# Two-block kernel, attention stages: class-ordered copies moved from ScalarE and VectorE to GpSimd, with a new order of the steps

**Profiler page.** How to read it: one execution, slowest core, us unless ns; L and a number is a source line. 1 busy time by engine, 2 the same in 40 slices (tenths; PEclk the granted TensorE clock), 3 DMA queues, 4 the chain that set the end, 5 groups by cost and what they waited for, 6 DMA issues and landing times.

```text
span 2312.9 us, 30904 instructions
## 1 busy us (share of the span) xinstructions
PE 2296.9 (99%) x11190; PEld 1923.3 (83%) x11190; DVE 1245.3 (54%) x1831; ACT 931.4 (40%) x1476; POOL 820.6 (35%) x549
## 2 busy tenths in 40 slices
PE   9999999999999999999999999999999999999999
PEld 7888888888888888888888888888888888878887
DVE  6444773864444442236855434566666676642435
ACT  5422222343333331224344223477677766731112
POOL 4322222355555543332465455522122222223322
PEclk9999999999999999999999999999999999999999
DMA  4111222232222242222322232433343434353223
GB/s 168 64 46 37 92 91 91 87 141 83 84 85 87 89 161 97 91 82 101 136 78 73 96 115 87 164 110 110 105 123 109 118 93 126 99 193 127 100 109 119
DMA packets 93970, 240.99 MB, mean 104 GB/s; under 512 B 30928, under 2 KB 35504, under 8 KB 93744
## 3 DMA queue, kind: packets, MB, share of 16 engines
q1 hardware_dynamic: 77504, 183.50, 24.5%
q10 hardware_dynamic: 16368, 56.15, 6.1%
HBM read 179.18 MB, written 60.42 MB: 104 GB/s over the span
## 4 chain that ended last, share of the span: by engine, by line
PE 96%; DVE 2%; DMA 1%; issue 0%; ACT 0%; SPq 0%; DVEq 0%; ACTq 0%
PE dense L921 19%; PE dense L923 18%; PE dense L922 18%; PE dense L1113 9%; PE dense L1115 9%; PE dense L1114 9%; PE aux L1305 1%; PE aux L1261 1%; PE aux L1260 1%; PE aux L1312 1%; PE aux L1288 1%; PE aux L1285 1%; PE aux L1202 1%; PE aux L1281 1%; PE aux L1067 1%; PE aux L1300 0%
## 5 line engine op out<-in xcount | busy, mean ns | idle before, releaser
L793 POOL TENSOR_TENSOR w_lo<-w_raw,w_hi 128x512 fp32r<-128x512 f32 x246 | 380.4, 1567 | 1064.2 <-ACT w_hi L1422 1055.2
L921 PE MATMUL dense<-x_hi,w_hi 128*128 128x512 f32 x1424 | 568.3, 399 | 2.9 <-DVE x_lo L2072 2.9
L922 PE MATMUL dense<-x_lo,w_hi 128*128 128x512 f32 x1424 | 556.4, 391 | 0.0
L923 PE MATMUL dense<-x_hi,w_lo 128*128 128x512 f32 x1424 | 556.2, 391 | 0.0
L1422 ACT CAST w_hi<-w_raw 128x1024 fp32r<-128x1024 f32 x121 | 127.0, 1050 | 542.1 <-PE dense L923 527.6
L923 PEld LDWEIGHTS dense<-x_hi,w_lo 128*128 128x128 f32 x1424 | 267.7, 188 | 57.8
L849 POOL TENSOR_TENSOR w_lo<-w_sums,w_hi 128x512 fp32r<-128x512 f32 x144 | 230.1, 1607 | 229.1 <-ACT w_hi L1588 229.0
L921 PEld LDWEIGHTS dense<-x_hi,w_hi 128*128 128x128 f32 x1424 | 268.1, 188 | 51.9 <-DVE x_lo L2072 3.3
L922 PEld LDWEIGHTS dense<-x_lo,w_hi 128*128 128x128 f32 x1424 | 268.5, 189 | 45.5
L1113 PE MATMUL dense<-x_hi,w_hi 128*128 128x512 f32 x576 | 225.8, 392 | 1.1 <-DVE work L2404 0.9
L1115 PE MATMUL dense<-x_hi,w_lo 128*128 128x512 f32 x576 | 224.3, 389 | 0.0
(11 more groups left out here) (330 smaller groups left out, 3824.7 us busy)
## 6 DMA issues: line engine op xcount, KB each, us to landing
w_raw<-weights SPq DMA_DIRECT2D x163, 512.0 KB, 3.6
w_raw_b<-weights SPq DMA_DIRECT2D x34, 512.0 KB, 4.4
kept_qkv<-work ACTq DMA_DIRECT2D x24, 512.0 KB, 2.9
kept_m<-work ACTq DMA_DIRECT2D x22, 512.0 KB, 2.6
work<-kept_m SPq DMA_DIRECT2D x22, 512.0 KB, 3.3
residual<-xT SPq DMA_DIRECT2D x16, 512.0 KB, 6.7
kept_x<-residual ACTq DMA_DIRECT2D x16, 512.0 KB, 2.6
att_q<-kept_qkv SPq DMA_DIRECT2D x32, 256.0 KB, 5.2
```

The lines of the kernel that those rows point to most:

```text
L793: last = pool.tensor_tensor(WL[:, u.slot, at4], WR[:, u.slot, at4], WH[:, u.slot, at4].bitcast(f32), ALU.subtract)
L921: pe.matmul(dst, WH[:, u.slot, k], hi, start=(k == 0), stop=False)
L922: pe.matmul(dst, WH[:, u.slot, k], lo, start=False, stop=False)
L923: last = pe.matmul(dst, WL[:, u.slot, k], hi, start=False, stop=(k == nk - 1))
```

**Timings so far.**

- time, median of 3 (lowest, highest): 2315.44 us (2315.04, 2316.97)
- the profiled execution: time; span: 2315.04 us; 2312.9 us
- busy share of PE, PEld, DVE, ACT, POOL: 99%, 83%, 54%, 40%, 35%
- the chain that ended last, by engine: PE 96%, DVE 2%, DMA 1%
- granted TensorE clock, mean: 0.998
- one pair of the loop, 1727.5 to 1794 us: busy PE, DVE, ACT, POOL: 66.50, 46.02, 47.21, 16.02 of 66.50 us
- end of the attention, 1993 to 2031 us: busy PE: 35.12 of 38.00 us

**Reference program.**

```python
def dilated_attention(q, k, v):
    qh, kh, vh = heads(q), heads(k), heads(v)          # 16 heads of 64
    slopes = 2.0 ** (-8.0 * arange(1, N_HEADS + 1) / N_HEADS)
    outs = [dilated_pattern(qh, kh, vh, slopes, w, d)
            for (w, d) in ((128, 1), (512, 4), (2048, 16))]
    m_all = max over the patterns of m
    alphas = [l * exp(m - m_all) for (_, m, l) in outs]
    return sum(a * o) / sum(alphas)

# second_block
y_a = chunked_spatial_gating(gelu(a_u), gelu(a_v), ...) * silu(a_gate)
y_b = dilated_attention(q, k, v) * silu(b_gate)
g_a, g_b = split(sigmoid(gate_logits))
merged = g_a * (y_a @ w_proj_a) + g_b * (y_b @ w_proj_b)
x = rmsnorm(x + merged @ w_out)
```

**Patch.** Four things at once. (1) The class copies of the queries (QSC) and values (VTC) leave ScalarE, and the low class keys (KLC) leave VectorE; GpSimd makes all three, KLC now as a difference of the keys K2 and the high class keys KHC. What was a read in order and a write by class is now a read by class and a write in order, in the copy of KHC too, which stays on ScalarE. (2) The three order strings change: in even stages PE turns the probabilities later (t0 behind group 10 and not 8), scores come sooner, and in odd stages s1 to s3 and t1 move by one group. (3) The product of the mixed branch with its gate moves on GpSimd from stage 3 of a pair to stage 1, and its store with it. (4) The load of the next mixed tile comes before the next queries and keys, and at the end one wait for all stores stands ahead of the loads in place of one wait each.

```diff
 PE_STEPS = [
-    "//s0///s1///t0 t1//s2 o0 o1 t2/t3/s3///o2 o3 v0 v1",
-    "s4/s5/t0 s6/s7 s0//s1 t1/s2/s3/o0/t2 o1//t3////o2 o3 c0 c1",
+    "//s0//s1///s2///t0/s3 t1//o0 t2 t3 o1//o2 o3 v0 v1",
+    "s4/s5/t0 s6/s7 s0/s1/s2/s3 t1///o0 t2//o1/t3/o2/o3/c0 c1",
 ]
 ACT_STEPS = [
-    "c1 O x V Q e0 K p0 p1 e1 j6 j7 w p2 p3 a d e2 e3",
-    "a v0 v1 w O e4 p0 e5 e6 e7 e0 e1 p1 e2 e3 p2 k p3 q y c0 d",
+    "O c1 a d x K e0 w j6 p0 p1 j7 e1 e2 p2 p3 e3",
+    "w v0 v1 a O e4 e5 p0 e6 e7 e0 e1 p1 e2 e3 p2 q p3 y k c0 d",
 ]
 DVE_STEPS = [
-    "u0 c1 r0 u1 j0 j1 j2 j3 j4 j5 r1 O l0 l1 r2 n0 K l2 l3 r3 m n1 n2 n3",
-    "v0 v1 r4 r5 r6 r7 l0 r0 r1 O r2 r3 l1 m l2 k l3 b q c0",
+    "O c1 r0 u0 r1 u1 j0 j1 j2 r2 j3 j4 j5 l0 n0 l1 m r3 l2 l3 n1 n2 n3",
+    "v0 v1 r4 r5 r6 r7 r0 r1 l0 r2 r3 O l1 b l2 m l3 q k c0",
 ]
@@ SyncE, loop and end
-                load_qk(j + 1, 0, False)
-                swap_stats(Pair(0, j), 1)
-                load_mixed(j)
+                load_mixed(j)
+                load_qk(j + 1, 0, False)
+                swap_stats(Pair(0, j), 1)
...
+            sp.wait_ge(sp_ya, 16 * KT)
             sp.wait_ge(q_lo, 2 * HEADS)
...
-                sp.wait_ge(sp_ya, 16 * k + 16)
@@ GpSimd
+            def classes(pair, h):
+                pool.wait_ge(q_lo, pair.count(4, 2 * h + 1))
+                pool.wait_ge(k_hi, pair.count(4, 2 * h + 2))
+                pool.wait_ge(k_lo, pair.count(4, 2 * h + 1))
+                pool.tensor_tensor(class_rows(KLC[:]), by_class(K2[:]), class_rows(KHC[:]).bitcast(f32), ALU.subtract
+                                   ).then_inc(k_lo, 1)
+                pool.tensor_copy(class_rows(QSC[:]), by_class(QS[:, HALF:S]).bitcast(f32)).then_inc(q_lo, 1)
+
             def stage(pair, m, before=None, done=None, head=True):
                 if before:
                     split(pair.unit(m).plus(1))
-                if m == 1 and done:
-                    gate_y(done[0])
-                if m == 3:
+                if m % 2 == 0:
+                    classes(pair, m // 2)
+                if m == 1:
+                    pool.wait_ge(vt_step, pair.count(5, 2))
+                    pool.wait_ge(sp_t[0], pair.count(16, 16 * 12))
+                    if done:
+                        gate_y(done[0])
+                    pool.tensor_copy(class_rows(VTC[:]), by_class(VT[:])).then_inc(vt_step, 1)
                     pool.wait_ge(evac, pair.unit(0).count(1))
                     pool.wait_ge(mx_in, pair.count(16, 16))
                     pool.tensor_tensor(MXL[:], MXL[:], AG[:], ALU.mult).then_inc(ya_up, 1)
@@ TensorE: waits of the value transposes
-                    pe.wait_ge(vt_step, pair.count(5, 1))      (v_transposes)
+                    pe.wait_ge(vt_step, pair.count(5, 3))      (v_class_transposes)
@@ ScalarE
-                act.copy(to_classes(KHC[:]), in_turn(KH[:].bitcast(f32))).then_inc(k_hi, 1)
-            def class_queries(pair, h):
-                act.wait_ge(q_lo, pair.count(4, 2 * h + 1))
-                act.copy(to_classes(QSC[:]), in_turn(QS[:, HALF:S].bitcast(f32))).then_inc(q_lo, 1)
-            def class_values(pair):
-                act.wait_ge(v_in, pair.count(16, 16))
-                act.wait_ge(sp_t[0], pair.count(16, 16 * 12))
-                act.copy(to_classes(VTC[:]), in_turn(VT[:])).then_inc(vt_step, 1)
+                act.copy(KHC[:].rearrange("p (r a) -> p r a", r=4), by_class(KH[:]).bitcast(f32)).then_inc(k_hi, 1)
...
-                if m == 2:                                     (store of MXL)
+                if m == 1:
                     act.wait_ge(ya_up, pair.count(1, 1))
                     act.dma_start(d_ya[pair.index()], MXL[:]).then_inc(sp_ya, 16)
@@ VectorE
-            def class_keys(pair, h):
-                dve.wait_ge(k_lo, pair.count(4, 2 * h + 1))
-                if h or pair.reg is not None or pair.off:
-                    dve.wait_ge(s_ready, pair.count(24, 12 * h))
-                dve.tensor_copy(to_classes(KLC[:]), in_turn(KL[:].bitcast(f32))).then_inc(k_lo, 1)
```

More of the change, by code:

```diff
@@ L364, in by_class @@
             return t.rearrange("p (a r) -> p r a", r=4)
[L366 to L372, removed]
         def class_rows(t):
@@ L1219, in v_transposes @@
                     pe.wait_ge(v_in, pair.count(16, 16))
-                    pe.wait_ge(vt_step, pair.count(5, 1))
                 for b in range(4):
@@ L1228, in v_class_transposes @@
                 if q == 0:
+                    pe.wait_ge(vt_step, pair.count(5, 3))
                     pe.wait_ge(ttr, pair.count(24, steps_before(1) + 8))
@@ L1906, in store @@
             def store(pair, m):
-                if m >= 2:
+                if m == 1:
+                    act.wait_ge(ya_up, pair.count(1, 1))
+                    act.dma_start(d_ya[pair.index()], MXL[:]).then_inc(sp_ya, 16)
+                elif m >= 2:
                     act.wait_ge(evac, pair.unit(m).count(1))
                     act.dma_start((d_ga, d_gb)[m - 2][pair.index()], GAB[:, m - 2]).then_inc(sp_t[m - 2], 16)
-                if m == 2:
-                    act.wait_ge(ya_up, pair.count(1, 1))
-                    act.dma_start(d_ya[pair.index()], MXL[:]).then_inc(sp_ya, 16)
             def gated_hi(k):
@@ L1946, in stage @@
                         class_keys(pair, m // 2)
[L1947 to L1950, removed]
                     elif kind == "j":
@@ L1965, in stage @@
                             act.wait_ge(pv, pair.count(16, 0))
-                        act.wait_ge(vt_step, pair.count(5, n + (2 if kind == "v" else 4)))
+                        act.wait_ge(vt_step, pair.count(5, n + (1 if kind == "v" else 4)))
                         act.copy((VHL if kind == "v" else VCL)[:, :, 4 * n:4 * n + 4, 0:DH].rearrange("p h b d -> p b h d"),
@@ L2698, in stage @@
                         head_k(*after(pair, m))
-                    elif kind == "K":
-                        class_keys(pair, m // 2)
                     elif kind == "m":
```

**After the run.** Change in run time: +1.1%.

The changed kernel takes 2341.1 us (median of 4, 2339.67 to 2344.15) against 2315.24 us for the kernel before (4 runs): ratio 1.0113, 95% interval 1.0096 to 1.0131. It is slower by 25.9 us; 2314.1 us was forecast.

The account below looks back on a forecast made before the run. The prediction took TensorE to set the time in the attention loop. From 2315.4 us it took 0.9 us at the attention's end and 0.4 us in the first pair, giving 2314.1 us, between 2309.0 and 2318.0.

Parts of the forecast that it names:

- TensorE bounds the loop: Attention loop: TensorE is busy all 66.50 us of a pair, so seven of eight pairs should keep their 66.4 us.
- Work taken off ScalarE and VectorE and given to GpSimd is off the path: Each pair: 4.3 us off ScalarE, 2.5 us off VectorE, perhaps 10 us onto GpSimd, none of it on the path.
- The danger is GpSimd being late with the class values: Odd stage: GpSimd's value copy, estimated at 2.5 us, ends 1.2 us before TensorE turns the values.
- The strongest slower case of the prediction: GpSimd's by-class reads at half rate: copy 5 us, TensorE waits 1.3 us in 8 pairs, about 2326 us; slower 0.12.
- The end of the attention shrinks by 0.9 us: End of the attention: last scores one group sooner, so joint statistics and TensorE's next input come about 0.9 us sooner.
- the first pair by 0.4 us: First pair of the attention loop: a few tenths may go, entered in the sum as 0.4 us.

**Why the prediction was wrong.**

The forecast was 2314.1 us, 1.3 us less than before, and the changed kernel took 2341.1 us. The main cause: GpSimd's long instructions now run at the very time when VectorE has instructions that work from SBUF to SBUF, or on two SBUF inputs, queued in front of results that TensorE needs at once. Such an instruction ends only after the GpSimd instruction beside it, and TensorE waits behind it. In one even stage of the changed kernel three scalings that took 0.88 us undisturbed took 5.30 us, one behind each of three GpSimd instructions in a row (low weights, 2.59 us for two, and low class keys, 2.95 us), and TensorE then waited 1.13 us for the low part behind them. Letting GpSimd make the class keys and queries a few microseconds later, with nothing else touched, took the kernel from 2341.1 to 2325.2 us. Moving the product of the mixed branch back to its old stage on top of that, with its store and load, gave 2319.5 us, and the new order alone stood at 2318.5 us against 2314.6 us before.

Step by step:

- *TensorE bounds the loop, with 66.4 us a pair, and no matmul is added.* Right as a reading of the kernel before. In the changed kernel the round grew to 70.1 us, and every wait of TensorE that the loop shows is for VectorE.
- *Work taken off ScalarE and VectorE and given to GpSimd is off the path as long as results are in time.* This is the step that failed. It counted busy time for each engine by itself: GpSimd 16 of 66.5 us, VectorE 46. It priced VectorE's part as 2.5 us less a pair. VectorE in fact lost 2.5 us of copies a pair and grew by about 11 us in the rest, because late scaling, bias and low keys were held up by GpSimd: 371 to 850 ns, 1276 to 2166 ns, 1226 to 2193 ns on average, and the first early scaling 287 to 1418 ns.
- *The danger is GpSimd being late with the class values.* The margin came out as forecast, partly by luck: the copy ended 1.2 us before TensorE turned the values (1737.54 against 1738.73 us). The gate product in front of it ended 4.2 us before that turn, where 3.7 us were forecast, and the copy then took 3.07 us and not 2.5. With the old order, where no bias met it, it ran at 2.05 us. TensorE never waited for GpSimd in the loop; the price was paid by the engine beside it. The strongest slower case of the prediction, a late copy and 2326 us, had the sign but not the mechanism, and was 15 us short.
- *The end of the attention shrinks by 0.9 us, and the first pair by 0.4 us.* The wait for the next input shrank from 2.9 to 0.7 us, but the wait for the late probabilities grew from 1.7 to 2.7 us, and new waits for low parts and low keys make up 2.2 us, so TensorE waited 5.6 us there and not 4.6. With the new order alone the two waits went to 1.9 and 2.7 us: what the input gained the late probabilities lost. From its first score to the first turn of the class values the first pair took 0.7 us longer in the changed kernel, where a gain was forecast.
- *Nothing was said of what the new order does to VectorE.* Before, all six late scalings of a stage ran at 1730.75 us, 4.6 us behind the start of the value turns, and GpSimd's low weights began 7 us later. After, the last three of them stand behind the third score reduction, and ScalarE makes the high weights early, so GpSimd begins within 0.4 us of the fourth and goes straight on with the class keys. That is why neither half costs much alone. The new order alone cost 3.9 us. The moved work with the old order cost nothing that can be measured (2314.2 against 2314.6 us), although VectorE was held up for some 38 us there too: the held instructions had slack. About 22.5 of the 25.9 us are the meeting of the two.

In the kernel before, the late scalings are over (1732.42 us) 5.3 us before GpSimd begins (start, us):

```profile
1730.75 1.67 DVE L2639 TENSOR_SCALAR att_p_late<-att_p_late,late_shares 128x256 f32<-128x256 f32 x6
...
1737.75 3.31 POOL L793 TENSOR_TENSOR w_lo<-w_raw,w_hi 128x512 fp32r<-128x512 f32 x2 [16.32 <-ACT w_hi L1422]
```

The Trainium skill, page "SBUF — State Buffer", section "Who interferes with whom", says that VectorE's second SBUF port pair is GpSimd's only one, that whoever starts first keeps it for a whole instruction while the other stands still, and that VectorE needs it for two SBUF inputs or in a two-port mode, which a scaling from SBUF to SBUF can enter. This case agrees on both sides: the four groups of those two kinds grew by 93 us, each late scaling that began beside a GpSimd instruction ended 0.15 us after it, and the reductions and low parts that read one input from PSUM stayed at 422 and 685 ns, also where they ran beside GpSimd. That it is this port pair, and not some other shared resource, rests on the page; the runs show which kinds of instruction are held up and until when.

What stays open: the 3.9 us of the new order alone. Its trace has the late scaling at 456 ns and the bias at 2.14 us on average, the latter beside GpSimd's gate product, with the third low part behind it and 1.4 us of waits at the early turns over six rounds, which fits the same cause, but no run took these collisions away alone. The product of the mixed branch was not put back without its store and load, so the 5.7 us of the three are not split. Nor do TensorE's visible waits (2.3 us a round in the changed kernel) add up to the 3.6 us lost; the rest may lie in gaps that the modelled matmul ends hide, as the weight loads waited 1.57 us a round at o0 where the matmuls show 1.2 us.

**What to carry to other kernels.**

Before work is moved to GpSimd, look in the timeline at what VectorE runs at that moment: an instruction with two SBUF inputs, or one from SBUF to SBUF, may last until GpSimd's is over, and all that queues behind it on VectorE is late as well. What it costs is set by what stands behind the held instruction and not by the busy shares of the two engines; the same moved copies cost nothing in one order and 22 us in another. If the work must stay on GpSimd, first try to start it later, behind a semaphore of VectorE's urgent result: here one such wait won back 15.9 us.

**What the runs showed of the hardware.**

- One GpSimd instruction holds up one VectorE instruction, but a row of them without a gap catches a row of VectorE instructions: three 128 x 256 scalings took 1.10, 1.37 and 2.99 us, each ending 0.15 us after one of three GpSimd instructions (1.29, 1.34 and 2.95 us).
- An instruction with two large SBUF inputs ends later still: bias and low keys (1.26 and 1.22 us alone) ended 1.1 us after the GpSimd instruction that they met.
- It goes both ways. GpSimd's product of the mixed branch (128 x 1024, two inputs) took 2.41 us before and 3.37 us where it started 0.18 us behind VectorE's low part of the queries (1.31 us, two SBUF inputs); VectorE's low keys, next in line, then waited for the product. The class copy of the values took 2.05 us without such a meeting and 3.07 us where it started while the bias still ran.
- On ScalarE it made no difference whether the class order was in the write or in the read: 2.07 us before, 2.03 us after for the high class keys, against 1.05 us for the same number of elements in order.
